# Holding a weight split on GpSimd during the normalisation, another share of its tiles, and a shorter first warm-up

**Trace summary.** How to read it: one execution, slowest core, us unless ns; L and a number is a source line. 1 busy time by engine, 2 the same in 40 slices (tenths; PEclk the granted TensorE clock), 3 DMA queues, 4 the chain that set the end, 5 groups by cost and what they waited for, 6 DMA issues and landing times.

```text
span 1706.2 us, 17000 instructions; the slowest of 8 cores (1695.5 to 1706.2 us)
## 1 busy us (share of the span) xinstructions
PE 1507.8 (88%) x6708; PEld 1128.7 (66%) x6708; DVE 815.5 (48%) x1145; ACT 428.9 (25%) x751; POOL 1041.9 (61%) x543
## 2 busy tenths in 40 slices
PE   6989899999999999979999999999999998623555
PEld 5767777888888887756778888888767765300001
DVE  1089533566056613877046631664243531565553
ACT  3224532222012202257042210221132521201000
POOL 5767326788788875760558887888726410356662
PEclk9999999999999999999999999999999999856556
DMA  5322102233333332210235333333233369689996
GB/s 160 99 74 75 50 15 86 87 96 92 97 99 99 99 99 72 77 50 1 64 100 159 98 99 99 99 94 95 84 100 113 98 221 332 210 288 325 319 323 224
DMA packets 60287, 216.29 MB, mean 127 GB/s; under 512 B 7120, under 2 KB 8016, under 8 KB 59952
## 3 DMA queue, kind: packets, MB, share of 16 engines
q1 hardware_dynamic: 38880, 141.58, 27.5%
q0 software_dynamic: 18432, 67.12, 12.2%
q10 hardware_dynamic: 2896, 6.52, 1.3%
HBM read 214.79 MB, written 0.26 MB: 126 GB/s over the span
## 4 chain that ended last, share of the span: by engine, by line
PE 71%; DVE 11%; DMA 7%; ACT 4%; issue 3%; POOL 2%; another core or an unknown queue 1%; POOLq 0%; DVEq 0%; ACTq 0%
PE bank L384 34%; PE bank L425 24%; PE bank L1035 2%; DMA XN<-in_peer_u,ro_experts 2%; PE bank L1357 2%; DMA w_hi_spent<-in_peer_v,ro_experts 1%; DMA hT_lo_spent<-in_peer_u,ro_experts 1%; DVE gla_b L870 1%; DMA expert_rows_a<-in_peer_v,ro_experts 1%; DVE gla_la L874 1%; DVE hT_lo L493 1%; DVE gla_la L868 1%; DVE XN L528 1%; PE bank L1027 1%
## 5 line engine op out<-in xcount | busy, mean ns | idle before, releaser
L2162 POOL TENSOR_TENSOR w_hi<-w_raw,zero 128x1024 fp32r<-128x1024 f32 x202 | 389.3, 1927 | 450.5 <-PE bank L425 271.2
L2164 POOL TENSOR_TENSOR w_lo<-w_raw,w_hi 128x1024 fp32r<-128x1024 f32 x202 | 506.7, 2508 | 15.9
L384 PE MATMUL bank<-hT_hi,w_hi 128*128 128x512 f32 x848 | 331.7, 391 | 2.3 <-DVE hT_lo L493 2.3
L384 PE MATMUL bank<-hT_lo,w_hi 128*128 128x512 f32 x848 | 330.5, 390 | 0.0
L384 PE MATMUL bank<-hT_hi,w_lo 128*128 128x512 f32 x848 | 330.4, 390 | 0.0
L384 PEld LDWEIGHTS bank<-hT_hi,w_hi 128*128 128x128 f32 x848 | 159.5, 188 | 37.8 <-issue 4.0
L384 PEld LDWEIGHTS bank<-hT_hi,w_lo 128*128 128x128 f32 x848 | 159.6, 188 | 33.3
L384 PEld LDWEIGHTS bank<-hT_lo,w_hi 128*128 128x128 f32 x848 | 159.6, 188 | 33.1 <-issue 0.2
L425 PE MATMUL bank<-w_hi,hT_hi 128*128 128x512 f32 x416 | 166.3, 400 | 10.2 <-ACT gla_v L782 5.8
L425 PE MATMUL bank<-w_lo,hT_hi 128*128 128x512 f32 x416 | 164.7, 396 | 0.0
L425 PE MATMUL bank<-w_hi,hT_lo 128*128 128x512 f32 x416 | 163.9, 394 | 0.0
(11 more groups left out here) (427 smaller groups left out, 2030.0 us busy)
## 6 DMA issues: line engine op xcount, KB each, us to landing
w_raw<-in_weights SPq DMA_DIRECT2D x202, 512.0 KB, 3.5
tail_ring<-in_tail_weights SPq DMA_DIRECT2D x27, 512.0 KB, 8.9
hT_hi_spent<-in_tail_weights SPq DMA_DIRECT2D x10, 512.0 KB, 12.1
hT_lo_spent<-in_tail_weights SPq DMA_DIRECT2D x10, 512.0 KB, 12.5
w_raw<-in_tail_weights SPq DMA_DIRECT2D x9, 512.0 KB, 9.6
w_hi_spent<-in_tail_weights SPq DMA_DIRECT2D x7, 512.0 KB, 12.4
w_lo_spent<-in_tail_weights SPq DMA_DIRECT2D x5, 512.0 KB, 12.3
X<-in_x ACTq DMA_DIRECT2D x4, 512.0 KB, 10.4
```

Source lines behind the costliest of these rows:

```text
L384: mm = nc.tensor.matmul(bank[:, 0:n], w[:, s, k * P:(k + 1) * P], h[:, k, 0:n], start=(k == 0 and i == 0), stop=(k == KD - 1 and i == 2))
L2162: nc.gpsimd.tensor_tensor(w_hi[:, s, :], w_raw[:, s, :], zeros, ALU.add).then_inc(w_hi_done, 1)
L2164: nc.gpsimd.tensor_tensor(w_lo[:, s, :], w_raw[:, s, :], w_hi[:, s, :].bitcast(F32), ALU.subtract).then_inc(w_split, 1)
```

**Old kernel.**

| | before |
|---|---|
| time, median of 3 runs | 1712.26 us (1708.9, 1712.26, 1752.33) |
| profiled execution, its time | 1708.07 us |
| its span, slowest core | 1706.2 us |
| TensorE busy | 1507.8 us, 88% |
| VectorE busy | 815.5 us, 48% |
| ScalarE busy | 428.9 us, 25% |
| GpSimd busy | 1041.9 us, 61% |

**Reference program.**

```python
def rmsnorm(x, w):
    xf = x.astype(jnp.float32)
    y = xf * lax.rsqrt(jnp.mean(xf * xf, axis=-1, keepdims=True) + NORM_EPS)
    return (y * w.astype(jnp.float32)).astype(x.dtype)

    for i in range(DEPTH):                       # DEPTH = 2
        h = rmsnorm(x, norm_mix[i])
        ...                                      # x = x + gla_mixer(h, ...) or attn_mixer(h, ...)
        x = x + conv_ffn(rmsnorm(x, norm_ffn[i]), ffn_w_up[i], ffn_w_conv[i],
                         ffn_b_conv[i], ffn_w_down[i])
    ...
    # second block: h = rms_norm(x, mix_norm_g); proj = h @ w_in; ...
```

**Modification.** Three edits. GpSimd, ahead of the split of the second weight unit of each of the five stages, waits until VectorE has written its share of XN in that stage. VectorE normalises two and a half tiles instead of two, ScalarE one and a half. The first stage's warm-up has twelve matmuls instead of twenty.

```diff
+STAGE_UNITS = (0, 9 + 16 + 8, QKV_END - 12, FFN1_UNIT, MIX_UNIT)
...
             a.wait_ge(rs_ready, at.norm + 1)
-            for t in range(toks // 2, toks):
-                last = nc.scalar.activation(dst[:, t, :], src[:, t, :], ACT.Copy, scale=stat[:, 12 + t:13 + t])
+            for t, c in ((2, slice(D // 2, D)), (3, slice(0, D))):
+                last = nc.scalar.activation(dst[:, t, c], src[:, t, c], ACT.Copy, scale=stat[:, 12 + t:13 + t])
             last.then_inc(xa_ready, 1)
...
             v.wait_ge(rs_ready, at.norm + 1)
-            for t in range(toks // 2):
-                last = nc.vector.tensor_scalar(dst[:, t, :], src[:, t, :], stat[:, 12 + t:13 + t], None, ALU.mult)
+            for t, c in ((0, slice(0, D)), (1, slice(0, D)), (2, slice(0, D // 2))):
+                last = nc.vector.tensor_scalar(dst[:, t, c], src[:, t, c], stat[:, 12 + t:13 + t], None, ALU.mult)
             last.then_inc(xn_ready, 1)
...
                 if u >= RING:
                     pool.wait_ge(w_used, u - RING + 1)
+                if u - 1 in STAGE_UNITS:
+                    pool.wait_ge(xn_ready, STAGE_UNITS.index(u - 1) + 1)
                 nc.gpsimd.tensor_tensor(w_hi[:, s, :], w_raw[:, s, :], zeros, ALU.add).then_inc(w_hi_done, 1)
...
             pe.wait_ge(w_split, 1)
-            pe_warm(pe, 20, w_hi[:, 0, 0:512], w_hi[:, 0, 0:P])
+            pe_warm(pe, 12, w_hi[:, 0, 0:512], w_hi[:, 0, 0:P])
             pe.wait_ge(c_in, 64)
```

**After the run.** Change in run time: -0.56%.

The changed kernel takes 1698.85 us (median of 8 runs, 1696.44 to 1725.64), the kernel before 1709.15 us in as many. The ratio of the two is 0.9944 with a 95% interval of 0.9926 to 0.9961, so 9.6 us less, between 6.7 and 12.6.

The account below looks back on a forecast made before the run. TensorE was taken to bound the kernel (88% of the span). Gains of 5.0 us where later stages normalise X and 2.1 us at the start, about 7 us, led from 1710 to 1712 to 1704 us, range 1698 to 1712.

Parts of the forecast that it names:

- mechanism at the four later stage heads: Normalising X in four later stages: with GpSimd's split held, VectorE's share falls from 3.09 to 1.83 us, about 5 us in all.
- warm-up term: Program start: twelve warm-up matmuls instead of twenty end near 18.6, not 20.82, so transposes begin about 2.1 us earlier.
- the sum: Whole program: 5.0 us from later normalisations plus 2.1 us from the start, about 7 us or 0.4%.
- The held split costs nothing: Second stage: split held to about 287.7, second weight unit ready about 292, TensorE done with the first only at 300.4.
- The way to the other side: First stage: short warm-up leaves TensorE at lower clock, costing 10 us, ending about 1715; slower by over 2% 0.02.

**Why the prediction was right.**

The prediction was 1704 us in a range of 1698 to 1712, with no change by over 2% at 0.97. Measured were 1698.85 us and a ratio of 0.9944 [0.9926 to 0.9961]. The mechanism at the four later stage heads was right to 0.02 us. The size of the warm-up term was not, and the whole lies only 0.85 us inside the range: the forecast started from 1710 to 1712 us, where eight executions of the kernel before gave 1709.15, and what the first comparison has beyond the sum was in no term of it.

**Main cause: GpSimd's weight split no longer blocks VectorE's copies, and the tiles are shared evenly.** This gives 5.1 us, the largest part of what was measured. The claim was 1.26 us at each of the four later stage heads, as VectorE's 3.09 us for its share of the normalised tiles would become 1.83. It became 1.81. With GpSimd's wait ahead of the split (the hold) and the new share, but still twenty warm-up matmuls, the two feed-forward stages fell from 370.66 and 370.73 us to 369.39 and 369.47. Over four heads this is 5.1 us. In the second head of the kernel before, VectorE's first copy began at 285.84 us, under a GpSimd instruction that ended at 287.71. That copy alone:

```profile
L528 DVE TENSOR_SCALAR XN<-X,stat x1: 2422/2422/2422, 285.8 to 285.8; 128x1024 f32<-128x1024 f32 x1
```

It took 2.42 us, the copy behind it 0.74. The Trainium skill, page "SBUF — State Buffer", section "SBUF: two separate sides", says that VectorE in a two-port mode and GpSimd take a shared pair of ports as an exclusive lock for a whole instruction, and that the loser fully blocks. The trace agrees: the blocked copy took 1.67 us more than in the first head (0.75), and the GpSimd instruction had 1.87 us left when it began.

**The hold is what makes the new share pay.** The prediction priced both together. Separately, the hold alone brings 0.89 us a head, because ScalarE's two tiles at 2.19 us end last; the new share without the hold loses 0.41, because the extra half tile comes behind a blocked copy (3.48 us for VectorE's part).

**The held split costs nothing.** The claim was a second weight unit ready at about 292 us, wanted at 300. In the changed kernel it was ready at 289.0 and TensorE used the first unit until 296.0. VectorE's eight operations that write hT_lo, one operand of which lies in PSUM, take 5.36 us with GpSimd busy beside them, as they did with GpSimd idle. The Trainium skill, page "VectorE: DVE Perf Modes", section "Why PSUM operands drop a tier", says that the mode which needs both SBUF read ports isn't open to an operation with a PSUM operand; the unchanged 5.36 us agree.

**The warm-up term was mis-sized.** The step said that twelve warm-up matmuls instead of twenty let the transposes begin about 2.1 us earlier. On the profiled core they began 1.94 us earlier, the first four took 0.63 us instead of 0.45, and the first real matmul came 1.76 us earlier. Over eight cores, counted from the start of the normalisation, the gain was 1.2 us with the short warm-up alone (9.23 to 8.01), 1.3 with the whole change in the first comparison (9.23 to 7.96) and 1.6 when both kernels ran again on another chip (9.28 to 7.68). The 2.1 came from one core, whose warm-up ran from 13.51 to 20.82. On six others it begins at 11.0 to 12.7 us, so with twelve matmuls it ends before the normalised tiles are there, and ScalarE's 2.19 us set the time: with the short warm-up alone seven of eight cores need 7.90 or 7.91 us. With ScalarE's smaller share (1.76 us) the fastest need 7.49.

**The way to the other side came only in part.** The fear was that a short warm-up leaves TensorE at its lower clock through the transposes and the first units, which was put at 10 us. No core of the changed kernel did its first real matmuls slowly: after a first gap of 0.31 us they follow each other by 0.22 to 0.24 us, against 0.43 in the warm-up on the profiled core, where in the kernel before only the last seven of the twenty went at 0.23. (The granted clock reads 1.00 in the stretch of the slow warm-up matmuls too, so their pace is taken from their start times.) The slow pace did reach the transposes. On the profiled core the first two start 0.21 us apart instead of 0.11. On core 6, where TensorE sat idle for 2.37 us between its warm-up and its transposes, the granted clock was 0.50 (1.2 GHz) from 18 to 20 us:

```profile
18.00:20.00 2.00, 2.00 (x10) 2.00 (x11) 0.29 (x1) 0.84 (x2) 1.10 (x1) 0.50 0.64 258
```

Its transposes start 0.21 us apart until 20.66 us. From the first transpose to the first real matmul it needs 6.45 us where core 4 needs 5.58, so this cost 0.87 us there and not 10.

**The sum.** Predicted 7, by the measured terms 5.1 + 1.2 to 1.6, so 6.3 to 6.7. The first comparison gave 9.6 us (6.7 to 12.6), a second one, on another chip and at the lower clock, 5.2. What the first has over the terms is not assigned by an experiment of its own. Stretches that the change doesn't touch vary by as much: the end of the program, from the first expert gather, had 225.6 us in the first trace of the kernel before and 221.1 in the second, on another chip, with no line changed, and two cores of that first trace spent about 9 us more than the others ahead of the gather. What remains open is the second feed-forward stage of the changed kernel in its first trace, 371.4 to 373.7 us instead of 369.5. The granted clock fell to 0.81 there on all eight cores, from 872 to 877 us on. Cores that kept their clock show no such loss with the hold alone (369.85), the new share alone (371.12, as its head costs), the short warm-up alone (370.73) or the hold and the share together (369.47). But a fall to 0.81 at 869 to 876 us, lasting 160 us, came on two cores with the short warm-up alone and on four with the hold and the share, so it does not need all three edits. Whether the change makes it more frequent was not tested at full clock.

**What to carry to other kernels.**

When an operation on VectorE with one SBUF source takes three times its usual length now and then, look for a GpSimd instruction that runs at the same time. Moving that one by a wait on what VectorE has finished was free here, as the ring still had a unit ready for TensorE. Balance two engines only after the collision is gone, since before that the extra share lands on the engine that is blocked. Take the length of a warm-up from all cores and not from the slowest, because each starts it when its own first weights are split, here between 11.0 and 14.3 us in the kernel before.

**What was not expected of the hardware.**

A collision can come back elsewhere. In the attention stage the split of the third unit now lies over four small VectorE operations on SBUF (kernel before, then the changed one):

```profile
L1241 DVE TENSOR_TENSOR at_gain_turn<-cst,par x4: 412/416/417, 666.4 to 667.4; 128x256 f32<-128x256 f32 x4
```

```profile
L1242 DVE TENSOR_TENSOR at_gain_turn<-cst,par x4: 410/414/2386, 660.6 to 663.6; 128x256 f32<-128x256 f32 x4
```

One of them takes 2.39 us instead of 0.41. The attention stage still became 1.75 us shorter in the mean of the eight cores, where its head accounts for about 1.27, so this collision does not show in its length.

The shorter warm-up uncovers another wait. Core 6 of the changed kernel, chain of waits:

```profile
5.33 12.46 DMA gla_gate_up<-in_gate_up_b
17.79 0.04 issue
17.84 2.84 PE bank L476 x12
```

A small load that took 12.46 us ends last. TensorE starts its transposes at 17.84 us, though the normalisation that began at 14.62 takes 1.81. From the start of the normalisation to the first real matmul this core needs 9.67 us where the fastest cores need 7.49: 1.31 of the 2.2 us are the late start, 0.87 the transposes at the granted clock of 0.50.

The clock's drop in the second feed-forward stage, changed kernel, core 3, shows in the busy times by stretch (us, each engine's busy time with the number of its instructions, granted clock, DMA share, GB/s):

```profile
865.00:870.00 5.00, 5.00 (x24) 4.13 (x23) 0.00 (x0) 0.73 (x1) 2.31 (x2) 1.00 0.96 271
870.00:875.00 5.00, 5.00 (x23) 4.16 (x22) 1.50 (x2) 0.25 (x2) 3.70 (x3) 0.95 0.50 157
875.00:880.00 5.00, 5.00 (x21) 4.16 (x20) 3.46 (x3) 2.65 (x4) 4.18 (x2) 0.81 0.22 88
880.00:885.00 5.00, 5.00 (x21) 4.17 (x20) 2.19 (x3) 1.26 (x2) 3.71 (x2) 0.81 0.39 110
885.00:890.00 5.00, 5.00 (x22) 4.13 (x21) 1.50 (x2) 0.99 (x2) 2.97 (x3) 0.86 0.65 215
```

TensorE is busy all the time there, so a full engine says nothing of the pace at which it runs. The stage is 2 to 4 us longer than in the kernels whose clock stayed at 1.00, as much as two or three of the heads that this change shortened.
